# GpSimd's product of the recurrence in four pieces, in a hybrid decoder layer on eight cores

### What is the reference?

```python
h = rmsnorm(x, norm_mix_g) * (1.0 + sc1) + sh1
x_rnn, y_rnn, u_pool, g_a, g_b = split(h @ w_in)
xr = causal_conv(x_rnn, conv_w, conv_b)              # 4 taps
r = sigmoid(block_diag(xr, w_a) + b_a)
i = sigmoid(block_diag(xr, w_x) + b_x)
log_a = -8.0 * r * softplus(a_param)
a = exp(log_a)
bval = xr * i * sqrt(-expm1(2.0 * log_a))            # sqrt factor is 1 at the first token
h_t = a_t * h_{t-1} + bval_t                         # scan over 4096 tokens
branch_a = (gelu(y_rnn) * h_t) @ w_branch_a
branch_b = multiscale_pool(u_pool) @ w_branch_b
x = x + gt1 * ((sigmoid(g_a) * branch_a + sigmoid(g_b) * branch_b) @ w_out)
h = rmsnorm(x, norm_mlp_g) * (1.0 + sc2) + sh2
x = x + gt2 * (square(relu(h @ w_up)) @ w_down)
return rmsnorm(x, final_g)
```

### Which lines change?

`weigh(n)` issues four products of 128 x 256 in place of one of 128 x 1024; the semaphore is raised once, behind the last. And the lists of calls of all five engines are laid out anew: the same calls, in another order up to the start of the MLP.

```diff
             def weigh(n):
...
-                g.tensor_tensor(out=thi[n % 3][:], in0=thi[n % 3][:], in1=a2[:, i:i + 2, :], op=ALU.mult).then_inc(s["g_mu"], 1)
+                for j in range(2):
+                    for lo in (0, 256):
+                        ins = g.tensor_tensor(out=thi[n % 3][:, j, lo:lo + 256], in0=thi[n % 3][:, j, lo:lo + 256], in1=a2[:, i + j, lo:lo + 256], op=ALU.mult)
+                ins.then_inc(s["g_mu"], 1)
```

A part of the new order, TensorE's list:

```diff
-            merge_u(0)
-            merge_u(1)
+            for k in range(0, 4):
+                merge_u(k)
             gates(3, 1)
-            for k in range(2, 10):
+            for k in range(4, 11):
                 merge_u(k)
+            gates(4, 0)
+            merge_u(11)
+            merge_u(12)
             project_x(6, 0)
-            merge_u(10)
-            merge_u(11)
-            gates(4, 0)
-            merge_u(12)
             merge_u(13)
             project_x(6, 1)
-            gates(4, 1)
             merge_u(14)
             merge_u(15)
             u_half(-1, 0, 0)
...
+            transpose(3, 0)
+            gates(4, 1)
```

and VectorE's:

```diff
-            scan(0, 0)
+            taps(4, 2)
             evict_hT(2, 2)
             evict_hT(2, 3)
-            scan(0, 1)
+            scan(0, 0)
             evict_hT(2, 4)
             evict_hT(2, 5)
-            scan(1, 0)
+            scan(0, 1)
             evict_hT(2, 6)
             evict_hT(2, 7)
+            scan(1, 0)
+            evict_mg(1)
             scan(1, 1)
-            evict_mg(1)
-            gated_x(3)
-            taps(4, 2)
-            evict_mg(3)
             norm_x(3, 0)
             norm_x(3, 1)
+            evict_mg(3)
```

More of the change, by code:

```diff
@@ L487, in tensor @@
             u_half(-1, 0, 0)
-            for k in range(0, 5):
+            u_half(-1, 0, 1)
+            transpose(3, 0)
+            gates(4, 1)
+            for k in range(1, 5):
                 transpose(3, k)
@@ L499, in tensor @@
             u_half(0, 1, 0)
+            gates(6, 0)
             u_half(0, 1, 1)
+            gates(6, 1)
             u_half(0, 2, 0)
             u_half(0, 2, 1)
+            widen()
             u_half(0, 3, 0)
             u_half(0, 3, 1)
+            gates(7, 0)
             gate_b(0, 0)
[L506 to L510, removed]
+            pool_win(0, 0)
+            pool_win(0, 1)
+            for k in range(0, 8):
                 transpose(4, k)
-            for k in range(0, 4):
+            for k in range(2, 6):
                 pool_win(0, k)
-            gates(6, 0)
-            for k in range(4, 8):
-                pool_win(0, k)
+            gates(7, 1)
+            pool_win(0, 6)
+            pool_win(0, 7)
+            gate_b(0, 1)
             project_x(8, 0)
             project_x(8, 1)
-            gates(6, 1)
-            gate_b(0, 1)
             branch_b(0, 0)
-            gates(7, 0)
             gate_b(0, 2)
@@ L529, in tensor @@
             gate_b(0, 5)
+            project_x(9, 0)
             for k in range(0, 3):
                 transpose(5, k)
-            project_x(9, 0)
-            for k in range(3, 7):
+            gates(8, 0)
+            transpose(5, 3)
+            transpose(5, 4)
+            project_x(9, 1)
+            for k in range(5, 8):
                 transpose(5, k)
-            project_x(9, 1)
-            transpose(5, 7)
-            gates(7, 1)
             branch_b(0, 4)
@@ L558, in tensor @@
             branch_b(0, 7)
-            for k in range(0, 3):
-                pool_win(1, k)
+            pool_win(1, 0)
+            pool_win(1, 1)
             project_x(11, 0)
-            for k in range(3, 7):
+            for k in range(2, 6):
                 pool_win(1, k)
@@ L583, in tensor @@
             gate_b(1, 5)
+            gates(11, 1)
+            branch_b(1, 4)
             transpose(7, 0)
+            project_x(13, 0)
             transpose(7, 1)
-            gates(11, 1)
-            transpose(7, 2)
-            project_x(13, 0)
             project_x(13, 1)
-            for k in range(3, 7):
+            for k in range(2, 6):
                 transpose(7, k)
             gates(12, 0)
+            transpose(7, 6)
             transpose(7, 7)
-            branch_b(1, 4)
             gate_b(1, 6)
@@ L605, in tensor @@
             project_x(14, 1)
-            gates(12, 1)
             branch_b(1, 5)
             gate_b(1, 7)
-            for k in range(0, 3):
-                transpose(8, k)
+            gates(12, 1)
+            branch_b(1, 6)
+            transpose(8, 0)
             gates(13, 0)
+            transpose(8, 1)
             project_x(15, 0)
+            transpose(8, 2)
             project_x(15, 1)
@@ L843, in tensor @@
             gate_a(3, 5)
-            for k in range(0, 8):
-                transpose2(0, k)
+            mix_out(0, 2, 0)
+            mix_out(0, 2, 1)
+            mix_out(0, 3, 0)
+            mix_out(0, 3, 1)
+            branch_a(3, 4)
+            gate_a(3, 6)
+            mix_out(1, 0, 0)
+            for k in range(0, 4):
+                transpose2(0, k)
+            mix_out(1, 0, 1)
+            for k in range(4, 8):
+                transpose2(0, k)
+            mix_out(1, 1, 0)
+            mix_out(1, 1, 1)
+            branch_a(3, 5)
+            gate_a(3, 7)
+            mix_out(1, 2, 0)
+            branch_a(3, 6)
+            mix_out(1, 2, 1)
             mix_out(1, 3, 0)
             mix_out(1, 3, 1)
[L848 to L854, removed]
             mix_out(2, 0, 0)
@@ L857, in tensor @@
             mix_out(2, 1, 0)
+            branch_a(3, 7)
+            for k in range(0, 8):
+                transpose2(1, k)
             mix_out(2, 1, 1)
-            branch_a(3, 7)
             mix_out(2, 2, 0)
@@ L1139, in scalar @@
+            evict_hT(3, 0)
             tanh_gate(4, 1)
-            evict_mg(14)
+            evict_hT(3, 1)
+            evict_hT(3, 2)
             decay(4)
+            evict_hT(3, 3)
             evict_x(6, 0)
             evict_x(6, 1)
-            evict_u(-1, 0, 0)
-            for k in range(0, 4):
-                evict_hT(3, k)
             tanh_gate(5, 0)
             square_x(4, 0)
+            square_x(4, 1)
+            tanh_gate(5, 1)
+            evict_u(0, 0, 0)
             evict_x(7, 0)
@@ L1275, in scalar @@
             decay(12)
-            for k in range(0, 3):
-                evict_hT(8, k)
+            evict_hT(8, 0)
+            tanh_b(1, 7)
+            evict_hT(8, 1)
             tanh_gate(13, 0)
-            tanh_b(1, 7)
+            evict_hT(8, 2)
             evict_x(15, 0)
@@ L1284, in scalar @@
             decay(13)
+            tanh_b(2, 0)
             squares(12)
@@ L1523, in scalar @@
             relu(0, 3)
-            evict_h2(3, 0)
             square_ff(0, 3)
-            for k in range(2, 7, 2):
-                evict_h2(3, k)
             relu(0, 4)
             square_ff(0, 4)
+            square_x1(3, 3)
             relu(0, 5)
@@ L2032, in vector @@
             taps(2, 2)
-            gated_x(1)
             taps(2, 1)
             taps(2, 0)
+            gated_x(1)
             norm_x(1, 2)
@@ L2097, in vector @@
             taps(7, 1)
-            norm_x(4, 0)
-            norm_x(4, 1)
             taps(7, 0)
+            gated_x(6)
+            conv_end(7)
+            scan(4, 0)
             norm_x(4, 2)
             norm_x(4, 3)
-            conv_end(7)
+            scan(4, 1)
+            evict_pool(0, 1)
+            scan(5, 0)
             for k in range(4, 8):
                 evict_hT(4, k)
-            for k in range(1, 8, 2):
-                evict_pool(0, k)
-            gated_x(6)
+            evict_pool(0, 3)
+            evict_pool(0, 5)
+            scan(5, 1)
+            evict_pool(0, 7)
+            gated_x(7)
             norm_x(5, 0)
@@ L2167, in vector @@
             taps(12, 2)
+            taps(12, 1)
+            gated_x(11)
             gated_b(1, 2)
-            taps(12, 1)
+            taps(12, 0)
             norm_x(7, 2)
             norm_x(7, 3)
-            gated_x(11)
+            conv_end(12)
             gated_b(1, 3)
-            taps(12, 0)
-            conv_end(12)
             scan(9, 0)
             scan(9, 1)
+            gated_b(1, 4)
             late_row(0)
-            for k in range(4, 7):
+            late_row(1)
+            for k in range(4, 8):
                 evict_hT(7, k)
             taps(13, 2)
-            evict_hT(7, 7)
+            gated_x(12)
             taps(13, 1)
-            gated_x(12)
-            gated_b(1, 4)
             taps(13, 0)
+            late_row(2)
             norm_x(8, 0)
@@ L2225, in vector @@
             taps(16, 0)
-            scan(12, 1)
             late_row(8)
@@ L2260, in vector @@
             gated_b(2, 7)
+            conv_end(19)
             evict_pool(3, 1)
+            scan(15, 1)
             evict_pool(3, 3)
-            conv_end(19)
-            scan(15, 1)
             evict_pool(3, 5)
-            evict_pool(3, 7)
             late_row(14)
```

(226 more changed lines are left out.)

808 lines of the change are left out of this document (391 added, 417 removed).

### What did one profiled run look like?

How to read it: one execution, slowest core, us unless ns; L and a number is a source line. 1 busy time by engine, 2 the same in 40 slices (tenths; PEclk the granted TensorE clock), 3 DMA queues, 4 the chain that set the end, 5 groups by cost and what they waited for, 6 DMA issues and landing times.

```text
span 1174.2 us, 16376 instructions; the slowest of 8 cores (1164.5 to 1174.2 us)
## 1 busy us (share of the span) xinstructions
PE 1061.2 (90%) x5154; PEld 494.7 (42%) x5256; DVE 643.3 (55%) x916; ACT 643.1 (55%) x954; POOL 212.7 (18%) x291
## 2 busy tenths in 40 slices
PE   0467899999899997898989999999999999999997
PEld 0233344444444443343434445444444444444443
DVE  4577956698978788899977987003101310130022
ACT  3268788887657587768565245640462056107610
POOL 1313312243304444304221111000000000000000
PEclk9978999999999999998999999999999999999999
DMA  9999243158999899959974989802001200110111
GB/s 281 222 187 193 83 161 126 55 114 189 220 193 174 170 171 163 141 136 52 84 111 131 273 272 297 270 36 72 37 1 37 90 18 1 72 54 19 36 46 63
DMA packets 62739, 148.29 MB, mean 126 GB/s; under 512 B 6848, under 2 KB 22592, under 8 KB 61120
## 3 DMA queue, kind: packets, MB, share of 16 engines
q1 hardware_dynamic: 38336, 111.79, 31.6%
q0 software_dynamic: 24320, 35.46, 25.5%
HBM read 157.52 MB, written 41.95 MB: 170 GB/s over the span
## 4 chain that ended last, share of the span: by engine, by line
PE 71%; issue 8%; DVE 7%; ACT 6%; DMA 6%; POOL 2%; SPq 1%; DVEq 0%; ACTq 0%; POOLq 0%
PE ps L226 50%; PE ps L414 19%; DMA xt<-xin 3%; DMA ada<-w_adaT 2%; DVE xr L1821 2%; DMA w_x<-w_in 1%; POOL thi L2612 1%; DVE thi L1854 1%; DVE thi L1844 1%; DVE xr L1831 1%; PE ps L237 1%; DVE xn L1798 1%; ACT xr L951 1%; ACT a L984 1%; ACT thr L964 0%
## 5 line engine op out<-in xcount | busy, mean ns | idle before, releaser
L226 PE MATMUL ps<-h2T,wup 128*128 128x512 bf16 x1003 | 220.7, 379 | 1.1
L414 PE MATMUL ps<-wdn,ff 128*128 128x512 bf16 x1003 | 220.4, 379 | 1.1
L1950 DVE TENSOR_TENSOR ps<-ps,gtb 128x512 f32<-128x512 f32 x32 | 22.4, 700 | 331.6 <-PE ps L414 331.6
L414 PEld LDWEIGHTS ps<-wdn,ff 128*128 128x128 bf16 x1024 | 100.2, 98 | 120.8
L226 PEld LDWEIGHTS ps<-h2T,wup 128*128 128x128 bf16 x1024 | 100.1, 98 | 120.6
L1821 DVE SCALAR_TENSOR_TENSOR xr<-ps,vecs,xr 128x511 f32<-128x511 f32 (+2 forms) x192 | 131.8, 740 | 17.4 <-ACT xr L951 17.2
L1062 ACT ACTIVATE junk<-x1r 128x1024 bf16<-128x1024 f32 x16 | 16.9, 1057 | 206.5 <-DVE x1r L1954 206.5
L1854 DVE TENSOR_TENSOR_SCAN thi<-thr,hst,thi 128x512 f32<-128x512 f32 x64 | 96.3, 1533 | 19.0 <-POOL thi L2612 19.0
L1044 ACT ACTIVATE ps<-ps 128x512 f32<-128x512 f32 x128 | 74.5, 582 | 54.5 <-PE ps L226 54.4
L2575 POOL TENSOR_SCALAR stat<-stat 128x1 f32<-128x1 f32 (+1 forms) x47 | 13.4, 285 | 497.2 <-ACT junk L1062 322.7
L2612 POOL TENSOR_TENSOR thi<-thi,a 128x1024 f32<-128x1024 f32 x32 | 78.6, 2464 | 112.9 <-ACT a L984 111.3
(11 more groups left out here) (142 smaller groups left out, 1469.8 us busy)
## 6 DMA issues: line engine op xcount, KB each, us to landing
wTb<-w_adaT SPq DMA_DIRECT2D x32, 512.0 KB, 9.6
xt<-xin SPq DMA_DIRECT2D x29, 512.0 KB, 5.7
ada<-w_adaT SPq DMA_DIRECT2D x16, 512.0 KB, 17.9
q_up<-w_up POOLq DMA_DIRECT2D x32, 256.0 KB, 13.6
q_dn<-w_dn POOLq DMA_DIRECT2D x32, 256.0 KB, 19.8
x1b<-xin SPq DMA_DIRECT2D x16, 512.0 KB, 8.9
wup<-q_up SPq DMA_DIRECT2D x8, 1024.0 KB, 15.0
q_x<-x1b SPq DMA_DIRECT2D x16, 512.0 KB, 13.2
```

Of the source, the lines that this page charges most:

```text
L226: ins = pe.matmul(ps[b][:, lo:hi], lhsT=l, rhs=r_, start=(i == 0), stop=(i == len(pairs) - 1))
L414: ins = pe.matmul(ps[b][:, :], lhsT=ff[(32 * m + n) % NRING][:, i * P:(i + 1) * P], rhs=wdn[q][:, j, hs], start=(n == 0), stop=(n == 31))
L1950: v.tensor_tensor(out=ps[b][:, :], in0=ps[b][:, :], in1=gtb2[:, hs], op=ALU.mult).then_inc(s["d_o1"], 1)
```

### How fast was the old version?

| | before |
|---|---|
| time, median of 3 runs | 1176.73 us (1173.24 to 1298.09) |
| time of the profiled execution | 1175.86 us, span 1174.2 us on the slowest core |
| busy, slowest core | TensorE 1061.2, VectorE 643.3, ScalarE 643.1, GpSimd 212.7 us |
| TensorE busy, 0 to 100 us and 100 to 200 us | 40.15 and 86.76 us |
| TensorE busy, 200 to 300 us and 300 to 400 us | 95.04 and 95.12 us |
| GpSimd's product, 32 instructions | 78.6 us, mean 2464 ns |
| scans, 64 instructions | 96.3 us, mean 1533 ns |
| `gated_x`, 32 instructions | 44.5 us, mean 1392 ns |

### What did the forecast say?

The prediction took the kernel to be bound by TensorE, waiting from 60 to 700 us mostly for VectorE. Its sum: 1176 - 5 (pieces) + 3 (their cost) - 2 (new order) = 1172 us, range 1161 to 1184.

### What happened to the run time?

New time over old: 0.9893, so faster.

The changed kernel takes 0.9893 of the time of the kernel before (95% interval 0.9867 to 0.9919): 1.07% faster. The runs that the ratio compares are 1161.91 and 1162.87 us, those of before 1173.24 to 1176.73 us, so the gain is about 12.6 us. The median of all four runs, 1174.71 us, holds two runs in which the cores of one die ran at a lower granted clock; the ratio leaves such runs out.

What follows compares the result with a forecast made beforehand.

Steps and rivals of the forecast that it cites:

- the new order gives back 2 us: All engines' call lists: gates and products run somewhat more loosely, giving back 2 us of TensorE's 23 us of waits.
- the pieces bring 5 us, net of 3 us of cost 2 us: GpSimd's product in quarters: VectorE gets in sooner and regains 14 us, TensorE gains 5 us; extra instructions cost 3 us.
- a third of what VectorE gets back reaches TensorE: VectorE is only about 80% busy, so a third of its 14 us was let reach TensorE: -5 us.
- The cost of the pieces: GpSimd's product: three more instructions, about 0.6 us per product; some five products on the chain of waits: +3 us.
- The mutual hold: VectorE's scans and GpSimd's products each hold the other off until their own instruction ends; about 21 us of VectorE lost.
- The counter-case: TensorE waits more in the first 200 us, or scans stretch products past 5 us, making scans and casts late: about 1188 us.

### Why was the prediction right on the direction and the range, and wrong on the sum?

**The outcome.** The kernel was forecast at 1172 us, range 1161 to 1184, most likely within 2% of before. It takes 0.9893 of the time before (0.9867 to 0.9919), about 1162.4 us: in the range, 1.4 us from its lower edge, within 2%, and faster as forecast, but by 12.6 us where the sum said 4. The sum was 5 us gained by the pieces through VectorE, 3 us lost to their cost, and 2 us gained by the new order. The gain came from the term held to be the smallest, so the right direction is in part luck.

**The main cause is the new order, not the pieces.** With the new order alone and the product in one instruction the kernel took 0.9904 of the time before (0.9874 to 0.9934). With the pieces alone, in the old order, it took 1.0032 (1.0006 to 1.0057). With the new order kept only behind about 400 us it took 0.9905, and with the new order only ahead of that point 0.9969 (0.9948 to 0.9991). So most of the gain is made in the last tiles of the mixer, the part ahead of the MLP. TensorE's idle time from 475 us to the MLP falls from 10.8 us, mean of eight cores, to 1.5 in the changed kernel and to 3.1 with the late order alone. A smaller part goes with the clock, for which the sum had no term: up to the MLP the same matmuls kept TensorE busy for 620.7 us before, 618.0 in the changed kernel and 616.8 with the late order alone, and from 475 to 560 us the granted clock was 0.94 to 0.98 before and 0.98 to 1.00 in both others. It is not steady: with the whole new order and the product in one instruction the busy time was 620.9 us. Which calls of the late part do it stays open: with the new order kept only behind 475 us TensorE still idled 8.8 us there.

**The term "the new order gives back 2 us" was mis-sized.** It measured about 11 us (0.0096 of 1176). The prediction took as its pool three waits for VectorE, 23 us on the slowest core, of which two (7.1 and 6.4 us) lie ahead of 120 us, and asked for 2 us of it. It never asked in which stage TensorE's gaps stand. One gap that the late order removed shows what they are made of. Core 0 of the kernel before:

```profile
529.03 1.28 DVE L1866 TENSOR_TENSOR prodA<-gel,thi 128x1024 bf16<-128x1024 f32 x1 [0.17 <-DVE thi L1854]
...
530.45 1.28 ACT L1020 ACT_TABLE_LOAD   x1 [0.54 <-DVE prodA L1866]
...
531.74 0.60 ACT L1020 ACTIVATE gel<-ps 128x512 f32<-128x512 f32 x1
532.48 3.44 PE L226 MATMUL ps<-hM,w_ga 128*128 128x512 bf16 x8 [3.45 <-ACT gel L1020]
```

TensorE wants a bank of PSUM (the memory that its matmuls write) that the gelu has to empty. ScalarE first waits for VectorE's product to free `gel`, then loads a table for 1.28 us, then computes: 3.45 us of TensorE lost to a place in a list. With the new order kept behind 400 us, the wait for the gelu is gone behind 475 us. That VectorE was on average 80% busy did not say so; the stretch from 475 to 700 us did, where TensorE idled 10 of 225 us on this core.

**The term "the pieces bring 5 us, net of 3 us of cost 2 us" failed in the old order and can't be seen in the new one.** Its mechanism was right: a scan no longer waits for a whole product (longest scan 5246 ns before, 1807 after), and the pieces give VectorE back 21.4 us in the new order (624.8 to 603.4 us busy) and 30 in the old one, more than the 14 us forecast. What fell is the net: "a third of what VectorE gets back reaches TensorE" was to outweigh the cost. In the old order the pieces raise the time by 0.3% (1.0032), with TensorE's idle time from 60 to 400 us up from 30.6 to 38.0 us; in the new order one, two and four pieces give 0.9904, 0.9893 and 0.9893, whose intervals overlap. How much of a third arrived and how much the cost took from it, the runs do not tell apart.

**The cost of the pieces was sized by issue alone, and the larger part was left out.** A product in four pieces was taken to be 0.6 us longer. Undisturbed it is 0.4 us longer (2.79 us against 2.357), so that was about right. But the mean from its first start to its last end rose from 2.45 to 3.69 us in the old order and to 3.50 in the new one: VectorE gets in between the pieces also with work that is not urgent. The sum counted the hold as VectorE's loss only; it is a loss that either engine bears, and here two scans, the state copy and the next gate wait for the product. The share of the product on the chain of waits rose from 1% to 4% in the old order.

**The mutual hold** was read rightly from two rows (a scan of 2.81 us beside a product of 3.34). The Trainium skill, page "SBUF — State Buffer", section "Who interferes with whom", says that a VectorE instruction with two SBUF inputs contends with a GpSimd instruction that reads SBUF, and that the one that issues later is held until the other's instruction ends. The traces agree: that scan (two inputs in SBUF) ended 1.08 us behind the product, where a scan alone takes 1.28 us, and the convolution's steps, with one input in PSUM, kept their mean of about 740 ns in every kernel. The longest scan, 5.24 us, is longer than a product and a scan together (3.64 us); it is looked at below.

**The counter-case**, 1188 us by products of over 5 us, named a real effect: single products did take 5.64 us. With the pieces put into the old order that cost 3.8 us of mean core span and not 12 or more. The other way to it, more waits in the first 200 us, did not come: TensorE idled 69.5 us there before and 68.5 us after, mean of eight cores.

### What carries over to other kernels?

Where two engines hold each other off, as VectorE and GpSimd do here, cutting one's instruction into pieces did not remove the hold but handed part of it to that engine. Try it where the one that gets in is the more urgent, and keep work that can wait (here `late_row`, VectorE's rows for sums needed much later) away from the stretch. Before an order is judged, list the bottleneck engine's gaps by stage and follow each to the call that frees what it waits for; here 10 us of gaps in one stage of 225 us were worth more than the 21 us of busy time that the pieces took off an engine that was 80% busy. When a change has two parts, run each alone: the one it was named after was worth nothing measurable here.

### What did the runs show of the hardware that was not expected?

GpSimd's product seems to hold VectorE off before its own recorded start, while GpSimd still issues DMAs ahead of it. Core 0 of the kernel before, GpSimd's and VectorE's rows in order of time:

```profile
448.94 2.35 POOL L2612 TENSOR_TENSOR thi<-thi,a 128x1024 f32<-128x1024 f32 x1 [0.85 <-ACT a L984]
...
451.22 2.09 POOL L2628 DMA_DIRECT2D q_dn<-w_dn  x4
...
451.53 5.24 DVE L1854 TENSOR_TENSOR_SCAN thi<-thr,hst,thi 128x512 f32<-128x512 f32 x1 [0.61 <-POOL thi L2612]
...
453.32 2.36 POOL L2612 TENSOR_TENSOR thi<-thi,a 128x1024 f32<-128x1024 f32 x1
```

No product runs when the scan starts at 451.53 us, and the next one starts only at 453.32 us, 1.79 us later, time enough for a scan of 1.28 us. Yet the scan ends at 456.77 us, 1.09 us behind that next product's end, and the product itself was not stretched (2.36 us). In between GpSimd issued four casting DMAs. But the issues alone do not hold a scan. The same core, 100 us earlier, again with four issues right behind a product:

```profile
345.68 2.35 POOL L2612 TENSOR_TENSOR thi<-thi,a 128x1024 f32<-128x1024 f32 x1 [20.38 <-ACT a L984]
347.97 2.14 POOL L2625 DMA_DIRECT2D q_up<-w_up  x4
...
348.20 1.28 DVE L1854 TENSOR_TENSOR_SCAN thi<-thr,hst,thi 128x512 f32<-128x512 f32 x1 [5.02 <-POOL thi L2612]
```

This scan took its usual 1.28 us; the next product started at 350.13 us, 1.93 us behind the scan's start and not 1.79. On the eight cores of the kernel before, 41 scans began while GpSimd issued a DMA: 33 took 1.25 to 1.29 us, and the 8 held ones are the place at 451.53 us on each core. In the five kernels with the product in one instruction, every scan held in this way (64 of them) had a product 0.40 to 1.86 us behind its start; where the next product was 1.89 us or further off, or another instruction came first, the scan was not held. So what decides is how near the next product is when the scan starts, as if the product took hold up to 1.86 us ahead of its recorded start. That is read from the traces, and no run tried it by itself.

Nor does a small instruction escape. On the same core a VectorE instruction of eight columns, begun 0.04 us behind a product, took as long as the product:

```profile
530.69 2.34 POOL L2612 TENSOR_TENSOR thi<-thi,a 128x1024 f32<-128x1024 f32 x1
530.73 2.32 DVE L1914 SCALAR_TENSOR_TENSOR dv<-dv,vecs 128x8 f32<-128x8 f32 x1
```

In the same way the 28 additions of six columns took 8.3 us more in the kernel before than in the new order: four of them, each beside a product, took 0.8, 2.2, 1.8 and 4.0 us, where the median is 166 ns. The longest had begun at 594.79 us beside a DMA issue, 1.63 us ahead of its product.
